# Three blocks of a projection move from a linear stage into the attention that follows it

**Profiler page.** One profiled execution on the slowest core, in us unless ns is written; L12 is line 12 of the kernel. 1 busy time (PEld: TensorE's weight loads), 2 busy tenths in 40 slices (PEclk: granted clock), 3 DMA queues, 4 the chain that ended last, 5 costly groups with the idle time before them and its releaser, 6 DMA issues. The chain is left out here.

```text
span 4099.8 us, 31455 instructions
## 1 busy us (share of the span) xinstructions
PE 3013.3 (73%) x8957; PEld 1519.1 (37%) x8957; DVE 2517.5 (61%) x5820; ACT 658.5 (16%) x1727; POOL 1463.3 (36%) x1541
## 2 busy tenths in 40 slices
PE   6898665768587666846687844387178998999987
PEld 1444532214362113212223542124023557564655
DVE  0234677987887659987755377988965255113532
ACT  0102000211013001210132100121022023101321
POOL 0000065664547536765570025676674000000000
PEclk9999887986799888978898977698689987999699
DMA  7332299998989999989993359999998420323112
GB/s 259 128 123 89 83 396 384 383 371 275 381 325 388 362 400 378 385 337 385 370 409 116 113 203 406 382 391 371 410 400 349 144 93 1 144 104 134 42 62 77
DMA packets 359718, 1081.28 MB, mean 264 GB/s; under 512 B 32048, under 2 KB 38652, under 8 KB 358780
## 3 DMA queue, kind: packets, MB, share of 16 engines
q0 software_dynamic: 221184, 805.40, 50.7%
q1 hardware_dynamic: 138364, 273.87, 18.8%
HBM read 1073.92 MB, written 5.24 MB: 263 GB/s over the span
## 5 line engine op out<-in xcount | busy, mean ns | idle before, releaser
L1589 POOL DMA_INDIRECT lent<-in_peer_u_dram,picks_u x308 | 289.2, 939 | 778.3 <-POOLq L362 509.1
L1537 PE MATMUL psum<-lent,heads 128*128 128x512 f32 x616 | 344.9, 653 | 186.3 <-ACT heads L1521 130.6
L1521 ACT ACTIVATE heads<-common,dots 128x128 f32<-128x128 f32 x768 | 300.8, 400 | 927.0 <-PE psum L1537 590.8
L764 PE MATMUL psum<-ring,turned 128*128 128x512 f32 (+1 forms) x960 | 394.1, 572 | 64.4 <-PEq L362 36.0
L1491 DVE SCALAR_TENSOR_TENSOR lent<-lent,psum 128x1024 f32<-128x1024 f32 x308 | 367.0, 1218 | 57.1 <-DMA lent<-in_peer_u_dram,picks_u 52.2
L1589 POOL DMA_INDIRECT lent<-in_peer_v_dram,picks_u x308 | 293.7, 954 | 120.1 <-DVE psum L1499 45.1
L1141 PE MATMUL psum<-ring,turned 128*128 128x512 f32 x512 | 240.2, 630 | 72.4 <-DMA ring<-in_w_in_dram 62.2
L764 PEld LDWEIGHTS psum<-ring,turned 128*128 128x128 f32 x960 | 186.5, 196 | 267.3 <-issue 239.4
L1499 DVE SCALAR_TENSOR_TENSOR psum<-lent,dots,psum 128x512 f32<-128x512 f32 x306 | 230.6, 754 | 87.8 <-DMA lent<-in_peer_v_dram,picks_u 70.2
L1589 POOL DMA_INDIRECT proj<-in_peer_u_dram,picks_u x154 | 145.1, 942 | 372.5 <-POOLq L362 255.4
L1537 PEld LDWEIGHTS psum<-lent,heads 128*128 128x128 f32 x616 | 98.5, 193 | 426.3 <-DMA lent<-in_peer_v_dram,picks_u 267.6
(11 more groups left out here) (303 smaller groups left out, 5072.0 us busy)
## 6 DMA issues: line engine op xcount, KB each, us to landing
ring<-in_w_in_dram SPq DMA_DIRECT2D x37, 2048.0 KB, 8.1
ring<-in_ada_w_dram SPq DMA_DIRECT2D x20, 2048.0 KB, 18.8
ring<-in_w_out_dram SPq DMA_DIRECT2D x10, 2048.0 KB, 7.8
ring<-in_peer_wq_dram SPq DMA_DIRECT2D x10, 2048.0 KB, 8.3
lent<-in_w_in_dram SPq DMA_DIRECT2D x9, 2048.0 KB, 7.8
lent<-in_ada_w_dram SPq DMA_DIRECT2D x4, 2048.0 KB, 7.8
lent<-in_w_out_dram SPq DMA_DIRECT2D x4, 2048.0 KB, 7.7
ring<-in_w_mk_dram SPq DMA_DIRECT2D x4, 2048.0 KB, 14.3
```

Source lines behind the costliest of these rows:

```text
L764: mm = pe.matmul(psum[:, b % nb, 0:cols], lhs(k, it), w[:, kk, :], start=k == 0, stop=k == k_total - 1)
L1521: act.activation(diags[n % DIAGS], ident, ACT.Copy, scale=dots[:, j:j + 1]).then_inc(diag_ready.sem, 1)
L1537: pe.matmul(kept_row[:, 0:512], diags[n % DIAGS], row_slot(r)[:, 0:512], start=j == 0, stop=j == PICKS - 1).then_inc(pe_rows.sem, 1)
L1589: pool.indirect_dma_start(out=row_slot(r), out_offset=None, in_=tables_dram[which], in_offset=bass.IndirectOffsetOnAxis(ap=picks_u[:, t, j ...
```

**Starting point.**

| what | value |
|---|---|
| median of 3 runs | 4109.87 us |
| profiled execution, its time | 4101.61 us |
| profiled execution, its span | 4099.8 us |
| TensorE matmul busy | 3013.3 us (73%) |
| VectorE busy | 2517.5 us (61%) |
| ScalarE busy | 658.5 us (16%) |
| GpSimd busy | 1463.3 us (36%) |
| mean granted TensorE clock | 0.861 |

**Reference program.**

```python
def hybrid_mixer(h, w_in, ...):
    proj = h @ w_in                      # (256, 1024) @ (1024, 5912), float32
    (q_a, k_a, v_a, g_a, q_b, k_b, v_b, f_b, g_b, z_c, xbc_c, dt_c) = split(proj)
    ya = sliding_window_attention(rope(q_a), rope(k_a), v_a, sinks) * silu(g_a)
    yb = forgetting_attention(q_b, k_b, v_b, log_sigmoid(f_b + b_forget)) * silu(g_b)
    xbc = silu(causal_depthwise_conv(xbc_c, conv_w, conv_b))
    yc = ssd_chunked(...) + d_skip * xs          # from xbc and softplus(dt_c)
    yc = rms_norm(yc * silu(z_c), ssm_norm_w)
    return concatenate([ya, yb, yc]) @ w_out
```

**Patch.** The order of the nine token blocks becomes 5, then 0 to 4, then 6 to 8. The first linear stage computes block 5 alone (before: 0, 1, 5); the second, beside the small work, computes 0 to 4 (before: 2, 3, 4, 6, 7, 8). Blocks 6, 7 and 8, two token tiles each, are given to the attention stage as a filler of 48 matmuls (6 tiles of 8), of which one or two are issued at each of the 32 steps, between the scores of unit i and the transposes of unit i-2. They use two PSUM banks, so the scores have two banks in turn, not three. ScalarE copies each finished tile out. The temporaries of the attention move to the other half of `turned`, and the rotary turn waits for ScalarE's fourth copy.

```diff
-W2_FIRST, W2_REST = [0, 1, 5], [2, 3, 4, 6, 7, 8]
+W2_FIRST, W2_REST, W2_LAST = [5], [0, 1, 2, 3, 4], [6, 7, 8]
...
-    def attention_stage(units, temps, wide):
+    def attention_stage(units, temps, wide, filler=()):
         open_stage()
-        deep = 2 if host[0] else 3
+        deep = 2 if host[0] or filler else 3
         n = len(units)
+        pieces = sum(len(tiles) for _, tiles, _, _ in filler) * KD
+        def due(i):
+            return pieces * min(i + 1, n) // n
+        def fill(pe):
+            g = 0
+            for key, tiles, lhs, _ in filler:
+                w = take(pe, key)
+                for t in tiles:
+                    if g >= 2:
+                        pe.wait_ge(*emptied.at(g - 1))
+                    for k in range(KD):
+                        mm = pe.matmul(psum[:, 6 + g % 2, 0:w.shape[2]], lhs(k, t), w[:, k, :],
+                                       start=k == 0, stop=k == KD - 1)
+                        if k == KD - 1:
+                            mm.then_inc(*filled.one())
+                            if t == tiles[-1]:
+                                release(filled)
+                        yield
+                    g += 1
+        def empty(act):
+            g = 0
+            for key, tiles, _, store in filler:
+                for t in tiles:
+                    act.wait_ge(*filled.at(g + 1))
+                    store(act, t, psum[:, 6 + g % 2, :]).then_inc(*emptied.one())
+                    g += 1
+                    yield
...
         def tensor(pe):
+            filling, done = fill(pe), 0
             for i in range(n + 3):
...
                     mm.then_inc(*products.one())
+                while done < due(i):
+                    next(filling)
+                    done += 1
                 if 0 <= i - 2 < n:
...
         def scalar(act):
+            emptying, done = empty(act), 0
             for i in range(n + 2):
+                while i and done < due(i - 1) // KD:
+                    next(emptying)
+                    done += 1
...
             finish(dve, 10)
             finish(dve, 11)
+            dve.wait_ge(*read_a.at(4))
             for _ in rotate(dve):
                 pass
...
-        attention_stage(units, turned[:, 0:1792], 256)
+        def store(b):
+            def to_gates(act, t, src):
+                cols = min(512, W2_TOKEN_COLS - 512 * b)
+                return act.activation(proj2[:, t, 512 * b:512 * b + cols], src[:, 0:cols], ACT.Copy)
+            return to_gates
+
+        attention_stage(units, turned[:, 2048:3840], 256, [(("w_in2", l, b), range(2), normed, store(b)) for b in W2_LAST])
```

More of the change, by code:

```diff
@@ L164, in build_kernel @@
     ready_v, ready_a, ready_g = signal("ready_v"), signal("ready_a"), signal("ready_g")
+    filled, emptied = signal("filled"), signal("emptied")
     packs_loaded = signal("packs_loaded")
@@ L176, in build_kernel @@
     meeting = signal("meeting")
-    every = [products, read_v, read_a, step_v, step_a, ready_v, ready_a, ready_g, loaded, stored]
+    every = [products, read_v, read_a, step_v, step_a, ready_v, ready_a, ready_g, loaded, stored, filled, emptied]
     def open_stage():
@@ L238, in plan_second @@
         plan_block(("dt", l), w, W2_COLS - 16, W2_COLS)
-        for b in W2_FIRST + W2_REST:
+        for b in W2_FIRST + W2_REST + W2_LAST:
             plan_block(("w_in2", l, b), w, 512 * b, min(512 * b + 512, W2_TOKEN_COLS))
@@ L779, in tensor @@
             if beside:
-                pe.wait_ge(*read_a.at(nth[g - 7]))
+                if g > 7:
+                    pe.wait_ge(*read_a.at(nth[g - 7]))
                 beside[2](pe, (g % 8, (g + 1) % 8))
```

**Forecast.** TensorE was taken to bound linear stages and attention, at different clocks. Per layer -34.5 - 1 + 1.5 - 3 = -37 us, two layers -74 us, giving 4036 us, range 4015 to 4066; chance 0.88 of faster by over 0.2%.

**After the run.** The kernel now needs 1.8% less time.

| | before | after |
|---|---|---|
| median, 8 runs each | 4112.63 us | 4036.09 us |
| range | 4104.91 to 4119.96 us | 4032.86 to 4047.0 us |
| span of the profiled execution | 4099.8 us | 4037.1 us |

The ratio is 0.9821, with a 95% interval of 0.9809 to 0.9834: 76.5 us less by the medians. The forecast was 4036 us.

A forecast was written before the change was run, and what follows sets the result against it.

The forecast's parts named there:

- the two places: The linear stages and the attention: both bound by TensorE, the linear stages at full clock, the attention almost wholly at half.
- The sum: Per layer -34.5 - 1 + 1.5 - 3 = -37 us, over two layers -74 us.
- -34.5 (linear stages): Linear stages, per layer: 4 tiles of 6.87 us and 2 of 3.5 us leave, 34.5 us, all on the path.
- -1 (attention): Attention, per layer: own work shrinks from 77.6 to about 42 us at full clock; with 34.5 us of products, 76.5 us.
- +1.5 (the small work sticks out): End of the small work, per layer: sticks out further beyond the shorter second linear stage, +1.5 us.
- -3 (stages behind the attention at full clock): Turns and first products of the state-space stage, per layer: they start at full clock, -3 us.
- Why the clock is lost: Attention: begins at full clock, loses it while TensorE waits for the first softmaxes; filler from step 0 fills those waits.
- The other half of the argument: Attention: 512-column products make TensorE denser than in the state-space stage, which keeps 1.00 with short matmuls; full clock expected throughout.
- The way to the other side: Attention clock falls or stays at half despite filler: 69 us gained there for 34.5 saved, about 4182 us; slower, chance 0.09.
- Two score banks for three: Attention: two PSUM banks for the scores in place of three cost nothing at this pace.

**Why the prediction was right, and where its mechanism was incomplete.**

**The main cause of the outcome.** Two linear stages per layer lost 34.8 us of TensorE time (27.7 and 7.1 us), and the attention that took in those products did not get longer (77.6 us before, 77.9 us after), because TensorE now ran it at the full 2.4 GHz (granted clock 1.00) and no longer at 1.2 GHz (0.53). At full clock the attention's own work takes 77.9 - 34.5 = 43.4 us, 34.2 us less than before, and that pays for the products. (The two attentions with 13.7 us of added or moved products give 45.4 and 45.5 us by the same subtraction, so 43 to 46 us.) The proof is the kernel before with one unread product of 256 columns added at each step: no work moved, 13.7 us per layer added, clock 1.00, attention 59.1 us, and the whole kernel at 4071.3 us against 4114.8 us. Its other two differences, two score banks instead of three and another place for the temporaries, were also in the kernels that stayed at half clock.

**What bounds the two places: right.** The prediction put TensorE as the bound of both. A tile of the linear stage (128 tokens by 512 columns) costs 6.87 us before and after. In the attention TensorE has few gaps at half clock (2.9 us idle of 77.6): with one unread product of 128 columns per step, too little to hold the full clock, which is 13.7 us at half clock (32 times 0.43), the attention grew by 12.7 and 10.9 us in the two layers (77.6 to 90.3 and 88.5 us). At full clock and with nothing added this no longer holds: there TensorE waited for VectorE at each step of the stretch that shows it, 0.15 to 0.42 us.

**The sum: right.** Per layer it was put as -34.5 (linear stages), -1 (attention), +1.5 (the small work sticks out), -3 (stages behind the attention at full clock), together -37 us. The traces have -34.9, +0.3, +0.9, -3.5, and +0.5 in the turns of the first layer: -36.8 and -37.2 us. The attention's own work was estimated at 42 us and took 43.4. The last term is the least secure. It says that what follows the attention starts at full clock. That held in the change (7.7 us at a granted clock of 1.00 up to the first output of the state-space stage, 11.3 us at 0.60 before), but the same stretch took 9.1 us at 0.81 both behind an attention at full clock (unread products added) and behind one at half clock (blocks reordered alone). So the attention's clock does not fix it. That the forecast of 4036 us met the measured 4036.1 us to 0.1 us is luck: it started from 4109.9 us before, which later came out at 4112.6 us, and put the gain at 74 us where 76.5 us were measured, while the executions after the change range over 14 us.

**Why the clock is lost: this step was incomplete.** The prediction said that the attention loses the full clock while TensorE waits for the first softmaxes, and that the filler keeps it by filling those waits from step 0. With products added at the first 8 steps alone the clock stayed full for 15.0 us and then fell, with TensorE recorded busy for 60.8 of the 61.3 us that followed, and the kernel took 4109.6 us against 4116.9 us. So the attention's own small products lost the clock at its start and again behind step 8, in both layers. Before that second fall TensorE, at full clock, was waiting for VectorE's softmax work again, 0.15, 0.42 and 0.38 us in three steps; these waits come back when the filler stops, which the prediction did not see. Whether the waits or the small size of the products brings the clock down stays open: with one block as filler, waits of 0.22 to 0.39 us between 512-column products left it at 1.00. Once at half clock, TensorE is slow enough that the waits nearly vanish, and it stays there, busy and at 0.50.

The other half of the argument, that the 512-column products make TensorE denser, is the one that carries: with the filler held back until step 6 the clock was lost and came back 6.0 us after the first filler product, at a price of 7.1 us in the first layer (85.0 us of attention for 77.9). The Trainium skill, page "TensorE: Matmul & The Clock Gate", section "The HAM clock gate (the "warmup" mystery)", says that the throttled state is the default and that activity releases it. The run with added work agrees with the second half (0.53 to 1.00); no run here tests the first. The profile's busy time is no measure of that activity: 74.73 of 77.59 us busy went with a clock of 0.53.

**The amount moved: not seen.** The sum reads as if 34.5 us were gained by moving 34.5 us. With one block of the three as filler the gain was as large, within the noise: 4031.4 us, ratio 0.9796 (0.9779 to 0.9812), against 0.9821 (0.9809 to 0.9834) for three blocks, intervals that touch. The attention then took 59.2 us, 18.4 less than before, and 13.7 us were gone from the linear stages, together 32.1 us per layer. Three blocks give 34.8 - 0.3 = 34.5 us. The rest of the one-block gain comes from the end of the small work, which the longer products beside it hide: in its trace 5.6 us pass from the last token product to the turns, against 9.9 us with three blocks as filler.

**The way to the other side: real, though it did not happen.** The prediction priced a clock that stays at half in spite of the filler at 4182 us, and gave a slower kernel a chance of 9%. Added work that does not hold the clock does lose: 4135.0 us against 4116.9 us with 6.9 us of it per layer (one unread product of 128 columns per step). What separates it from the 4071.3 us of twice that work was not known from the trace before.

**Two score banks for three:** put at no cost. Nothing speaks against it, and it was not tested by itself. TensorE was recorded busy for 77.81 of the 77.88 us of the attention after, so it did not wait for a bank there.

**What to carry to other kernels.**

Look at the granted clock of each stretch before asking what overlaps with what: a stage of small products that TensorE walks through at 0.50 can be sped up by giving it more work. Here the first 13.7 us of products per layer paid (attention 18.4 us shorter); the further 20.8 us were only moved. Spread the large products over all its steps from the first on, and check the clock in the trace: with half of the work that held it here, the kernel lost 18 us instead of gaining 43.5. Prefer to leave work beside the stages whose VectorE chain needs cover, once the clock holds: with one block as filler the small work stuck out by 4.3 us less per layer than with three.

**What the runs showed of the hardware that was not expected.**

- A TensorE that is recorded busy nearly all the time can stay at 1.2 GHz: 60.77 of 61.26 us busy at 0.50, with products of 64 to 256 columns and transposes, and 88.20 of 88.36 us with one more product of 128 columns per step.
- The clock fell from 1.00 to 0.50 with no wait of TensorE longer than 0.42 us in the 15.0 us before (work added at the first 8 steps; products of 64 to 256 columns).
- 32 added products of 256 columns, or 16 of 512, per attention held 1.00 throughout (59.1 and 59.2 us); 32 of 128 columns did not (0.51 and 0.54; 90.3 and 88.5 us). What lies between was not tried.
- A lost clock came back in the middle of the stage, 6.0 us after 512-column products began, without any pause of TensorE (6.02 of 6.02 us busy at 0.50, then 1.00).
